# Second layer's Hyena filters moved in between the experts, and expert dots that read their token rows from PSUM

**Profile.** The page is one execution under the profiler, slowest core; times in us unless marked ns, Lnnn a source line. Parts: engine busy times, 40 slices in busy tenths (PEclk is TensorE's granted clock), DMA queues, the critical chain, the costliest instruction groups (busy, mean ns, idle before and its releaser), DMA issues.

```text
span 2749.2 us, 33456 instructions
## 1 busy us (share of the span) xinstructions
PE 2089.8 (76%) x10909; PEld 942.5 (34%) x10909; DVE 1789.9 (65%) x4265; ACT 721.1 (26%) x1830; POOL 1702.6 (62%) x1611
## 2 busy tenths in 40 slices
PE   6998889777788776677775796887788677667665
PEld 3565544332334432323211353334434222212221
DVE  5234777866687577888884455553576667666663
ACT  1112213522434122232321111432243212212221
POOL 1001666766667667676777766772267677777775
PEclk9978998877868986877766898789878676676766
DMA  9754999999899999999999999999699999999998
GB/s 320 284 197 150 389 395 358 378 367 388 335 361 353 393 392 369 357 393 371 389 377 371 372 397 382 344 359 395 221 361 366 400 393 394 380 391 380 360 359 311
DMA packets 322289, 979.41 MB, mean 356 GB/s; under 512 B 29225, under 2 KB 109147, under 8 KB 315591
## 3 DMA queue, kind: packets, MB, share of 16 engines
q0 software_dynamic: 228096, 855.74, 81.5%
q1 hardware_dynamic: 94022, 121.55, 12.8%
HBM read 974.76 MB, written 2.42 MB: 355 GB/s over the span
## 4 chain that ended last, share of the span: by engine, by line
PE 32%; POOL 19%; DMA 15%; issue 15%; DVE 10%; another core or an unknown queue 8%; ACT 1%; SPq 0%; DVEq 0%; POOLq 0%; ACTq 0%
PE bank L1225 12%; DMA t_rows<-peer_v,t_idx 9%; POOL t_rows L1478 8%; POOL t_rows L1467 7%; PE bank L1193 4%; PE bank L1008 4%; POOL t_spec L1467 2%; PE bank L1079 2%; DVE t_rows L1884 2%; PE bank L969 2%; PE bank L1165 2%; PE bank L1137 2%; DMA t_ring<-w_in 1%; PE bank L921 1%
## 5 line engine op out<-in xcount | busy, mean ns | idle before, releaser
L1225 PE MATMUL bank<-t_rows,t_diag 64*64 64x512 f32 x5480 | 981.2, 778 | 393.5 <-DMA t_rows<-peer_v,t_idx 221.8
L1478 POOL DMA_INDIRECT t_rows<-peer_v,t_idx x685 | 738.1, 1077 | 354.0 <-issue 165.7
L1884 DVE SCALAR_TENSOR_TENSOR t_rows<-t_rows,t_area_y 128x1024 f32<-128x1024 f32 x600 | 737.3, 1229 | 284.4 <-DMA t_rows<-peer_u,t_idx 238.7
L1467 POOL DMA_INDIRECT t_rows<-peer_u,t_idx x600 | 641.6, 1069 | 295.3 <-issue 205.3
L1225 PEld LDWEIGHTS bank<-t_rows,t_diag 64*64 64x64 f32 x5480 | 202.4, 159 | 931.9 <-DMA t_rows<-peer_v,t_idx 476.4
L1399 ACT ACTIVATE t_diag<-t_ident,t_wgt 128x64 f32<-128x64 f32 x768 | 250.6, 342 | 1034.0 <-PE bank L1225 425.1
L1884 DVE SCALAR_TENSOR_TENSOR t_spec<-t_spec,t_area_y 128x1024 f32<-128x1024 f32 x168 | 206.4, 1229 | 67.3 <-DMA t_spec<-peer_u,t_idx 45.7
L1193 PE MATMUL bank<-t_h2T,t_ring 128*128 128x128 f32 (+1 forms) x1280 | 225.4, 334 | 24.1 <-issue 19.1
L1193 PEld LDWEIGHTS bank<-t_h2T,t_ring 128*128 128x128 f32 x1280 | 194.9, 219 | 107.2 <-issue 91.8
L1467 POOL DMA_INDIRECT t_spec<-peer_u,t_idx x168 | 186.3, 1109 | 50.8 <-issue 50.8
L1008 PE MATMUL bank<-t_hT,t_ring 128*128 128x256 f32 (+1 forms) x816 | 183.7, 378 | 16.2 <-issue 5.2
(11 more groups left out here) (285 smaller groups left out, 2008.1 us busy)
## 6 DMA issues: line engine op xcount, KB each, us to landing
t_rows<-w_mod POOLq DMA_DIRECT2D x48, 1024.0 KB, 8.2
t_ring<-peer_wq SPq DMA_DIRECT2D x40, 1024.0 KB
t_ring<-w_in SPq DMA_DIRECT2D x33, 1024.0 KB
t_ring<-w_out SPq DMA_DIRECT2D x20, 1024.0 KB
t_rows<-peer_v,t_idx POOLq DMA_INDIRECT x685
t_rows<-peer_u,t_idx POOLq DMA_INDIRECT x600
t_room_m<-mod_scr SPq DMA_DIRECT2D x18, 512.0 KB
t_spec<-peer_u,t_idx POOLq DMA_INDIRECT x168
```

The costliest lines, as they stand in the source:

```text
L1225: last = nc.tensor.matmul(sum_bank[r][64 * c:64 * c + 64, :], diag[tok, n % DIAGS, :], v_rows[row][tok, c * 512:(c + 1) * 512], start=k == ...
L1467: pool.indirect_dma_start(u_rows[row], None, A["peer_u"], bass.IndirectOffsetOnAxis(idx[:, t, h, j:j + 1], 0)) \
L1478: pool.indirect_dma_start(v_rows[row], None, A["peer_v"], bass.IndirectOffsetOnAxis(idx[:, t, h, j:j + 1], 0)) \
L1884: done(V.scalar_tensor_tensor(out=u_rows[row], in0=u_rows[row], scalar=1.0, in1=area_y[:, t, :], op0=ALU.mult, op1=ALU.mult, accum_out=dot ...
```

**Old kernel.**

- time, median of 3 runs: 2772.1 us (2752.11 to 2777.86)
- profiled execution: 2751.11 us, span 2749.2 us
- mean granted TensorE clock: 0.797 of 2.4 GHz
- busy: TensorE matmul: 2089.8 us (76%)
- busy: VectorE: 1789.9 us (65%)
- busy: ScalarE: 721.1 us (26%)
- busy: GpSimd: 1702.6 us (62%)
- HBM traffic: 355 GB/s over the span

**Task.**

```python
def hyena_filters(n, lp):
    ...
    z = jnp.sin(freq * (feat @ lp['hy_w1'] + lp['hy_b1']))
    z = jnp.sin(freq * (z @ lp['hy_w2'] + lp['hy_b2']))
    h = (z @ lp['hy_w3']).reshape(n, HY_ORDER, 2, HY_WIDTH)
    window = jnp.exp(-t[:, :, None, None] * jnp.abs(lp['hy_decay']))
    return h * window                      # then its spectrum, used by the layer's long convolution

def peer_ffn(h, wq, keys, u, v):
    ...                                    # product-key top-k gives idx and gate: 8 heads x 16 experts
    act = jax.nn.gelu(jnp.einsum('thkd,td->thk', u[idx], xc))
    return jnp.einsum('thk,thkd->td', (gate * act), v[idx])

for li in range(2):
    x, xc = x + mod[2] * mixer(x, xc), ...
    x, xc = x + mod[5] * peer_ffn(x), ...  # the last layer has no context output
```

**Change tried.** The second layer's filter units (`f1`, `f2`, `fd`, `f3`, `sp`) leave the head stage and are placed at items 94 to 132 of the third tile's turn. Their inputs come in a load list of its own, their buffers are parts of `hT`, `qT` and `room_m`, and the load of `dft_cn`, `dft_s0` and `feat` is made a second time. Separately, for 372 of the 768 items the dots read the token rows not from SBUF (`area_y`) but from PSUM: a new unit `cp` copies the tile's 1024 columns once per tile into banks 4 and 5, now one tensor `pair`.

```diff
+FROM_BANKS = {2: (2 * TILE_ITEMS + 4, 3 * TILE_ITEMS), 3: (3 * TILE_ITEMS + 4, 3 * TILE_ITEMS + 72),
+              4: (4 * TILE_ITEMS + 72, 5 * TILE_ITEMS), 5: (5 * TILE_ITEMS + 4, 6 * TILE_ITEMS)}
...
-    out = f0[0] + f1[0] + m[0:1] + [("n1", 0, 2), ("n1", 0, 3)] + m[1:2] + [("n2", 0, 2), ("n2", 0, 3)] + m[2:3] + \
-        f0[1] + m[3:4] + f1[1] + [("n3", 0, 2), ("n3", 0, 3)] + m[4:] + [("co", 0)]
-    out += [("hT", 0, CTX, g) for g in range(4)] + [("cw",), ("fd", 0), ("fd", 1)]
+    out = f0[0] + m[0:1] + [("n1", 0, 2), ("n1", 0, 3)] + m[1:2] + [("n2", 0, 2), ("n2", 0, 3)] + m[2:3] + \
+        f0[1] + m[3:4] + [("n3", 0, 2), ("n3", 0, 3)] + m[4:] + [("co", 0)]
+    out += [("hT", 0, CTX, g) for g in range(4)] + [("cw",), ("fd", 0)]
...
-    out += woven(qkv[0:4], hy[6:12] + f1[2] + f1[3], mods[share[1]:share[2]]) + [("ldk", 0), ("ldr",)]
+    out += woven(qkv[0:4], hy[6:12], mods[share[1]:share[2]]) + [("ldk", 0), ("ldr",)]
...
+    out += [(FROM_BANKS[q][0] + 1, ("cp", q)) for q in (2, 3)]
+    f1 = filter_units(1)
+    out += timed(2 * T, ([("lf",)], 94, 94), (f1[0], 99, 99), (f1[1], 103, 103), ([("fd", 1)], 106, 106), (f1[2], 108, 120),
+                 (f1[3], 121, T + 4))
...
+    out += [(FROM_BANKS[q][0] + 1, ("cp", q)) for q in (4, 5)]
...
-        bank = [ctx.enter_context(nc.psum_tensor(f"bank{b}", [P, 512], F32)) for b in range(8)]
+        bank = [ctx.enter_context(nc.psum_tensor(f"bank{b}", [P, 512], F32)) for b in range(4)]
+        pair = ctx.enter_context(nc.psum_tensor("pair", [P, D], F32))
+        bank += [pair[:, 0:512], pair[:, 512:D]]
+        bank += [ctx.enter_context(nc.psum_tensor(f"bank{b}", [P, 512], F32)) for b in range(6, 8)]
...
-                       (dft_s0, A["k_dft_s0"]),
-                       (f_dec[1], A["hy_decay"][1].unsqueeze(0).to_broadcast([P, 1024])), (w3_sb[1], A["hy_w3"][1])]
+                       (dft_s0[0], A["k_dft_s0"])]
+        second_list = [(feat[1], A["k_feat"]), (w1_sb[1], A["hy_w1"][:, 1, :]), (w2_sb[1], A["hy_w2"][:, 1, :]),
+                       (f_dec[1], A["hy_decay"][1].unsqueeze(0).to_broadcast([P, 1024])), (w3_sb[1], A["hy_w3"][1]),
+                       (dft_cn[1], A["k_dft_cn"]), (dft_s0[1], A["k_dft_s0"])]
...
+                elif kind == "lf":
+                    wait_room_m(sp, u)
+                    wait_group(sp, ("V", 1, (2,), 1))
+                    wait_group(sp, ("s", 0, 3, MAPS - 1))
+                    for dst, src in second_list:
+                        sp.dma_start(dst, src).then_inc(second_in, 16)
...
                     if n == 0:
+                        if in_two(l, t):
+                            pe.wait_ge(dot_done, FROM_BANKS[3][1])
...
+                elif kind == "cp":
+                    done(V.tensor_copy(pair[:, :], area_y[:, QUEUE[u[1]][1], :]))
...
+                    first, end = FROM_BANKS.get(n // TILE_ITEMS, (0, 0))
+                    copied = first <= n < end
                     row, _, use = U_PLACE[n]
                     dve.wait_ge(u_in[row], 16 * use)
                     done(V.scalar_tensor_tensor(out=u_rows[row], in0=u_rows[row], scalar=1.0,
-                                                in1=area_y[:, t, :], op0=ALU.mult, op1=ALU.mult,
+                                                in1=pair[:, :] if copied else area_y[:, t, :], op0=ALU.mult, op1=ALU.mult,
                                                 accum_out=dots[:, b, j:j + 1]), dot_done)
```

More of the change, by code:

```diff
@@ L275, in before_experts @@
 def before_experts():
-    f0, f1 = filter_units(0), filter_units(1)
+    f0 = filter_units(0)
     m, lat = mod_units(0, 0), norm_units(0, LAT)
-    out = f0[0] + f1[0] + m[0:1] + [("n1", 0, 2), ("n1", 0, 3)] + m[1:2] + [("n2", 0, 2), ("n2", 0, 3)] + m[2:3] + \
-        f0[1] + m[3:4] + f1[1] + [("n3", 0, 2), ("n3", 0, 3)] + m[4:] + [("co", 0)]
-    out += [("hT", 0, CTX, g) for g in range(4)] + [("cw",), ("fd", 0), ("fd", 1)]
+    out = f0[0] + m[0:1] + [("n1", 0, 2), ("n1", 0, 3)] + m[1:2] + [("n2", 0, 2), ("n2", 0, 3)] + m[2:3] + \
+        f0[1] + m[3:4] + [("n3", 0, 2), ("n3", 0, 3)] + m[4:] + [("co", 0)]
+    out += [("hT", 0, CTX, g) for g in range(4)] + [("cw",), ("fd", 0)]
     hy, qkv, at = hyena_units(0, CTX), qkv_units(0, CTX), attention_units(0, 2)
@@ L562, in build @@
         keys_flat = keysT[:, :, :].rearrange("p h k -> p (h k)")
[L563 to L579, removed]
+        hT_flat = hT[:, :, :].rearrange("p k t -> p (k t)")
@@ new lines, in build @@
+        dft_cn = [keys_flat[:, 0:256].rearrange("p (t n) -> p t n", t=2), qT_lat[:, 1280:1536].rearrange("p (t n) -> p t n", t=2)]
+        dft_s0 = [keys_flat[:, 256:512].rearrange("p (t n) -> p t n", t=2), hT_flat[:, 1536:1792].rearrange("p (t n) -> p t n", t=2)]
+        feat = [keys_flat[0:EMB, 512:768], hT_flat[0:EMB, 768:1024]]
+        w1_sb = [keys_flat[0:EMB, 768:832], hT_flat[0:EMB, 1024:1088]]
+        w2_sb = [keys_flat[0:FW, 832:896], hT_flat[0:FW, 1088:1152]]
+        f_z1 = [gate5[0:FW, 0:256], hT_flat[0:FW, 512:768]]
@@ new lines, in build @@
+        f_z2 = [gate5[0:FW, 256:512], hT_flat[0:FW, 1792:2048]]
+        f_dec = [room_m[:, 0:1024], room_m[:, 0:1024]]
+        f_win = [[area_y[:, 0, :], room_m[:, 1024:2048]], [room_m[:, 1024:2048], room_m[:, 1024:2048]]]
+        f_hw = [room_m[:, 2048:2560], hT_flat[:, 0:512]]
+        f_arg = [room_m[0:FW, 2560:2816], hT_flat[0:FW, 1152:1408]]
+        f_rnd = [room_m[0:FW, 2816:3072], qT_lat[0:FW, 0:256]]
+        f_sum = [[sc_buf[:, :], qpT[:, :]], [hT_flat[:, 512:1024], hT_flat[:, 1024:1536]]]
@@ L580, in build @@
+        f_dif = [[cands[:, :], gate[:, :, :, :].rearrange("p t h j -> p (t h j)")], [qT_lat[:, 0:512], qT_lat[:, 512:1024]]]
+        spec_stage = [room_m[:, n * 512:(n + 1) * 512] for n in range(2)]
+        w3_sb = [v_sb[0:FW, :, :].rearrange("p t c -> p (t c)")[:, 0:1024], room_m[0:FW, 2048:3072]]
         rope_raw = area_y[:, 1, 0:384].rearrange("p (t c) -> p t c", t=2)
@@ L623, in build @@
         filter_in = sem("filter_in")
+        second_in = sem("second_in")
         x_in = sem("x_in")
@@ L757, in build @@
         first_list = [
-            (c_raw[:, :], A["c_cols"]), (ident[:, :], A["k_ident"]), (w1_sb, A["hy_w1"]), (w2_sb, A["hy_w2"]),
-            (feat, A["k_feat"]), (fcol[:, :, :], A["fcol"]), (cols[:, :], A["k_cols"]), (g1[:, :, :], A["g1"]),
+            (c_raw[:, :], A["c_cols"]), (ident[:, :], A["k_ident"]), (w1_sb[0], A["hy_w1"][:, 0, :]), (w2_sb[0], A["hy_w2"][:, 0, :]),
+            (feat[0], A["k_feat"]), (fcol[:, :, :], A["fcol"]), (cols[:, :], A["k_cols"]), (g1[:, :, :], A["g1"]),
         ]
         filter_list = [(f_dec[0], A["hy_decay"][0].unsqueeze(0).to_broadcast([P, 1024])), (w3_sb[0], A["hy_w3"][0]),
-                       (dft_c[:, :, :], A["k_dft_c"]), (dft_s[:, :, :], A["k_dft_s"]), (dft_cn, A["k_dft_cn"]),
-                       (dft_s0, A["k_dft_s0"]),
-                       (f_dec[1], A["hy_decay"][1].unsqueeze(0).to_broadcast([P, 1024])), (w3_sb[1], A["hy_w3"][1])]
+                       (dft_c[:, :, :], A["k_dft_c"]), (dft_s[:, :, :], A["k_dft_s"]), (dft_cn[0], A["k_dft_cn"]),
+                       (dft_s0[0], A["k_dft_s0"])]
+        second_list = [(feat[1], A["k_feat"]), (w1_sb[1], A["hy_w1"][:, 1, :]), (w2_sb[1], A["hy_w2"][:, 1, :]),
+                       (f_dec[1], A["hy_decay"][1].unsqueeze(0).to_broadcast([P, 1024])), (w3_sb[1], A["hy_w3"][1]),
+                       (dft_cn[1], A["k_dft_cn"]), (dft_s0[1], A["k_dft_s0"])]
         rest_list = [
@@ L847, in unit @@
                 elif kind == "ldk":
-                    wait_group(sp, ("sp", 1, 4) if u[1] == 0 else ("sc", 0, (1, 3), HEADS - 1))
+                    wait_group(sp, ("sp", 0, 4) if u[1] == 0 else ("sc", 0, (1, 3), HEADS - 1))
                     sp.dma_start(keysT[:, :, :], A["keysT"][u[1]]).then_inc(keys_in, 16)
@@ L853, in unit @@
                         sp.dma_start(dst, src).then_inc(mod_late, 16)
+                elif kind == "lf":
[4 more added lines that the diff above has]
+                        sp.dma_start(dst, src).then_inc(second_in, 16)
                 elif kind == "ldr":
-                    wait_spec_out(sp)
+                    wait_group(sp, ("f3", 0, 1, 1))
+                    sp.wait_ge(fsum_ready, 4)
                     sp.dma_start(rope_raw, A["k_rope"]).then_inc(rope_in, 16)
@@ L863, in unit @@
                     l, t = QUEUE[q]
-                    wait_group(sp, ("f3", 1, 1, 1))
+                    wait_group(sp, ("f3", 0, 1, 1))
                     wait_some(sp, x_upd, q)
@@ L932, in unit @@
                 if kind == "f1":
+                    if u[1] == 1:
+                        pe.wait_ge(second_in, 16 * len(second_list))
                     ps = open_group(u)
-                    close(nc.tensor.matmul(ps[0:FW, 0:256], w1_sb[:, u[1], :], feat, start=True, stop=True))
+                    close(nc.tensor.matmul(ps[0:FW, 0:256], w1_sb[u[1]], feat[u[1]], start=True, stop=True))
                 elif kind == "f2":
```

(47 more changed lines are left out.)

**Forecast.** TensorE was taken to pace the head stage; in the expert stages GpSimd issues two row gathers an item with transfers behind, capping the gain. 2772 - 20 (head) - 38 (dots) + 12 (cost) = 2726 us, range 2680 to 2768.

**Outcome.** The edit hardly moved the run time (-0.35%).

The kernel with the change takes 2750.4 us (median of 20 runs, 2736.8 to 2761.5), the one before 2760.2 us (20 runs, 2748.7 to 2783.7). The ratio is 0.9965, interval 0.9949 to 0.9981: 9.9 us faster, where 46 us were forecast. A few executions of some kernels took from 14% longer to more than twice as long, at another clock; they are in no median and no ratio here.

What follows compares the result with a forecast made beforehand.

Steps and rivals of the forecast that it cites:

- the row dots in PSUM: Expert stages: 372 of 768 items take one dot operand from PSUM, saving up to 97 us of GpSimd time, 38 us counted.
- How a dot holds up a gather: Expert stages: VectorE reading two SBUF operands holds up GpSimd's descriptor writing; a gather takes 1.89 us instead of 0.94 us.
- The step that failed: Expert stages: GpSimd is seldom held by others, so a good part of its saving should count, taken as 40%, 38 us.
- the cap: Expert stages: the transfers, at 370 to 380 GB/s with a best of about 400, limit what the GpSimd saving brings.
- Head stage: Start of the kernel, TensorE-paced, about 250 us: the second layer's filters leaving and a shorter load list take 20 us off.
- Cost of the moved work: Expert stages: 6 us for 2.3 MB more traffic and 6 us for VectorE work near 1265 to 1420 us.
- the term that failed: Expert stages: the 38 us gain forecast from dots that read one operand from PSUM.

**Why the prediction was wrong in size, and what the change did.**

The forecast was 2726 us, in a range of 2680 to 2768 us, with more than 1% faster as the likeliest outcome. Measured were 2750.4 us against 2760.2 us, ratio 0.9965: inside the range, the right way, and about a fifth of the gain.

**The main cause: the row dots in PSUM free GpSimd, and GpSimd's time is not what the end waits for.** The forecast gave this term 38 us. With the dots' change alone, the filters left in the head stage, the kernel took 2755.5 us against 2758.9 us (ratio 0.9989, 0.9965 to 1.0013), while GpSimd's busy time fell from 1702.6 to 1622.2 us. So 80 us less work on that engine moved the time by 3 us, with zero inside the interval and 38 us (0.986) far outside it. The other way to take it, the change against the filters' move alone, gives 2750.4 against 2756.8 us (ratios to before of 0.9965 and 0.9985, whose intervals overlap).

**How a dot holds up a gather was right.** The forecast read from one slow gather that VectorE, while it reads two SBUF operands, holds up GpSimd's issue of a gather. It does: gathers that begin inside such a dot took 1.26 us on average, those inside a dot with one operand in PSUM 0.94 us, those outside any dot 0.96 us. The freed time was right in size as well: up to 97 us were forecast, 80 us measured. The Trainium skill's "GPSIMD Engine Reference" (its first section, the table of TRN2 values) has GpSimd's SBUF interface as shared with VectorE, with contention when VectorE has two SBUF inputs; these three means agree with it. By the Trainium skill's "SBUF — State Buffer", section "SBUF: two separate sides", the loser is blocked for the whole instruction, not slowed; in the trace before, all 327 gathers that began 0.1 to 1.0 us into an SBUF dot ended 0.81 to 0.86 us after it, which fits. The same section of the Trainium skill limits the conflict for two SBUF inputs to GpSimd instructions that read SBUF, and infers that a `tensor_tensor` leaves descriptor writing alone. Here a `scalar_tensor_tensor` with two SBUF inputs did hold up the issue of gathers, and the measurement decides.

**The step that failed is the one from GpSimd's waits to the time.** The forecast read that GpSimd is seldom held by others, and concluded that a good part of what it saves should count, 40% of 97 us, capped by the transfers alone. Measured were 3 us of 80. The loop has a fixed number of row buffers, six of each kind and one or two more in part of the queue. A GpSimd that issues earlier meets a buffer whose row TensorE has not used yet: from 560 to 1780 us those waits grew from 106.0 to 131.7 us, and the waits for a dot to free a buffer from 18.6 to 40.5 us, together 47.6 us, against 48.6 us less busy time in that stretch. In the chain of work that ended last, GpSimd's share fell from 19% to 15% of the span, and VectorE's and TensorE's rose from 10% to 14% and from 32% to 35%. Few waits of an engine in such a loop don't show that its time is the one that counts.

**The transfers are not the cap either.** The forecast named them as the next limit. With the second-row gathers cut to half, 201 MB less of 979 MB, and the DMA engines busy 89% instead of 100% of the time late in the kernel, the kernel with the filters moved and its dots in SBUF took 2690.8 us against 2737.4 us before, only 1.7% (one run each). With that cut the PSUM dots still brought nothing (2701.3 us against 2690.8 us, one run each). With half of the weighted sum's products left out they cost 17 us (2749.7 against 2732.6 us), and with both cuts 18 us (2724.1 against 2706.4 us, four runs each). In those three pairs GpSimd's busy time fell by 97, 64 and 128 us. In the late items 644 to 767 the pace was 2.9 to 3.0 us an item whatever was taken away: 359.3 us before, 363.8 us with the change, and 355.9 to 366.0 us over all eleven profiles.

**What sets the pace in GpSimd's place stays open.** TensorE's time was meant to be tested by leaving out half of the weighted sum's products, but the two halves run side by side: an item's four recorded products took 1.07 us at 2.4 GHz and 1.97 us at 1.2 GHz, the eight of the full sum 1.09 and 1.98 us. VectorE's and ScalarE's work and the number of row buffers were not varied. TensorE waited 121.6 us less for rows in the pair with both cuts and 83.4 us more for nothing visible, in the uncut kernels, before against after, 37.4 us less and 59.1 us more. Why it waits so was not isolated, nor why the PSUM dots cost time once work is cut away; in those pairs 7 to 18 us of it are lost between items 260 and 456.

**Head stage: right in size.** Forecast were 20 us off by the second layer's filters leaving it. The first gather started at 241.8 us, against 268.0 us in the profile before (not the forecast's 250) and 254.2 us in the profile of a kernel with the same head stage at a higher granted clock (0.95 against 0.70 of 2.4 GHz from 175 to 250 us). Over nine profiles without those filters in the head stage and two with them the means are 243.5 and 261.1 us, 18 us apart. With the second layer's filters left out of the changed kernel altogether, it took 2740.8 us, ratio 0.9922 to before: 18 to 21 us.

**Cost of the moved work: right in size.** Forecast were 12 us. Between that kernel without filters (0.9922) and the full change (0.9965) lie 0.43%, 12 us (8 us by the medians), with intervals that overlap at their ends. Part of it sits where the filters are: items 350 to 384 took 106.4 us with them and 98.7 us without. How the forecast split the cost, 6 us for transfers and 6 us for VectorE, was not tested. The sum without the term that failed, 20 off and 12 on, is 8 us faster. The kernel that makes just that move took 2756.8 us against 2758.9 us, ratio 0.9985 (0.9963 to 1.0008), which holds 8 us and also nothing; the full change measured 9.9 us.

**What to carry to other kernels.**

An engine that rarely waits in a loop of several engines is not thereby the limit: when it is made faster, look at how many buffers it is ahead by and who frees them, and expect its saved time as a wait at that buffer unless the freeing engine has room. Before counting a conflict between two engines at full price, run the change alone. A test of the next limit costs one line, but look first whether the cut takes time off the engine: here half of the bytes of a gather did take busy time off the DMA engines, and half of the products took almost none off TensorE. Work that runs on the critical chain of a stage without overlap (here the head stage) can be worth moving even into a busy stage, but part of its price, here some 8 to 12 of 20 us, is paid again there.

**What the runs showed of the hardware that was not expected.**

Products of 64 rows and 64 columns of weights that write to different halves of the partitions run side by side on TensorE: an item's eight recorded products (two halves of the columns) took 1.09 us and four (one half) 1.07 us at a granted clock of 1.00, 1.98 and 1.97 us at 0.50. The busy time of the whole weighted sum fell by 4% when half of its products were left out.

TensorE has stretches of several us in which the weight loads come one by one, 0.7 us (or twice that) apart, where eight take 0.2 to 0.3 us otherwise, with no wait that the profile shows. The one below, 9 us long, is at a granted clock of 0.83 (2497 to 2508 us), against 0.69 in the 11 us before it and 0.81 in the 11 us after. The timeline of TensorE's weight loads in the changed kernel (start, duration, idle before):

```profile
2496.82 0.20 PEld L1251 LDWEIGHTS bank<-t_rows,t_diag 64*64 64x64 f32 x7
...
2500.04 0.15 PEld L1251 LDWEIGHTS bank<-t_qT,t_diag 64*64 64x64 f32 x2 [1.25 <-issue]
2501.47 0.13 PEld L1251 LDWEIGHTS bank<-t_qT,t_diag 64*64 64x64 f32 x1 [1.27 <-issue]
2502.19 0.13 PEld L1251 LDWEIGHTS bank<-t_rows,t_diag 64*64 64x64 f32 x1 [0.59 <-issue]
2502.91 0.13 PEld L1251 LDWEIGHTS bank<-t_rows,t_diag 64*64 64x64 f32 x1 [0.59 <-issue]
2504.33 0.18 PEld L1251 LDWEIGHTS bank<-t_rows,t_diag 64*64 64x64 f32 x1 [1.28 <-issue]
...
2508.85 0.31 PEld L1251 LDWEIGHTS bank<-t_rows,t_diag 64*64 64x64 f32 x8 [0.22 <-issue]
```

An item's eight recorded products, 1.1 or 2.0 us otherwise, take four or more here, and engines behind stand still: in one such stretch of the kernel with both cuts and PSUM dots, from 2330 to 2341 us, ScalarE had waited 17.4 us and VectorE 8.6 us by its end. How much time the stretches take in all depends on the rule by which they are counted. With four or more loads of the weighted sum in a row that are 0.55 to 0.9 or 1.2 to 1.6 us apart, after 250 us, it is 19 us before, 16 us with the filters moved alone, 13 us with the PSUM dots alone, 35 us with the change and 48 us without the second layer's filters. So they are not shown to come with the PSUM dots. What ends them, and whether they come from the supply of instructions, from PSUM or from elsewhere, stays open.
